# Opening normalisation of x moved beside the context's down-projection, and the key/value products of the context behind x's product 3

**Profiler page.** How to read it: one execution, slowest core, us unless ns; L and a number is a source line. 1 busy time by engine, 2 the same in 40 slices (tenths; PEclk the granted TensorE clock), 3 DMA queues, 4 the chain that set the end, 5 groups by cost and what they waited for, 6 DMA issues and landing times.

```text
span 2378.4 us, 34534 instructions
## 1 busy us (share of the span) xinstructions
PE 2249.5 (95%) x11674; PEld 1767.7 (74%) x11674; DVE 1656.3 (70%) x2752; ACT 1015.3 (43%) x1665; POOL 687.5 (29%) x418
## 2 busy tenths in 40 slices
PE   8999989999889799989999999999999999999998
PEld 5766567766568689976867688888777676888886
DVE  8775688775697677546687576676666965766765
ACT  5344633345634466545263444442242634444421
POOL 3211134211133256632101333334221023333342
PEclk9999999999999999999999999999999999999999
DMA  5421224412143245534110244436441002434463
GB/s 209 177 81 52 91 107 156 156 66 72 62 172 115 65 140 182 177 128 145 54 37 19 89 150 142 148 137 234 167 142 53 29 22 86 159 136 156 141 233 139
DMA packets 81101, 286.86 MB, mean 121 GB/s; under 512 B 9009, under 2 KB 11218, under 8 KB 80564
## 3 DMA queue, kind: packets, MB, share of 16 engines
q1 hardware_dynamic: 80948, 284.95, 35.0%
HBM read 282.82 MB, written 2.10 MB: 120 GB/s over the span
## 4 chain that ended last, share of the span: by engine, by line
PE 50%; DVE 3%; issue 1%; ACT 1%; DVEq 0%; ACTq 0%
PE banks L1207 6%; PE banks L1205 6%; PE banks L1201 6%; PE banks L1224 3%; PE banks L1230 3%; PE banks L1223 3%; PE banks L890 3%; PE banks L891 3%; PE banks L895 3%; PE banks L1049 2%; PE banks L1079 2%; PE banks L1068 2%; PE banks L912 1%; PE banks L907 1%; PE banks L908 1%
## 5 line engine op out<-in xcount | busy, mean ns | idle before, releaser
L1528 ACT ACTIVATE wh_t<-ring 128x1024 fp32r<-128x1024 f32 x264 | 279.0, 1058 | 496.9 <-PE banks L1207 298.0
L2014 DVE TENSOR_TENSOR wl_t<-ring,wh_t 128x512 fp32r<-128x512 f32 x264 | 203.2, 771 | 286.4 <-ACT wh_t L1528 281.8
L2371 POOL TENSOR_TENSOR wl_t<-ring,wh_t 128x512 fp32r<-128x512 f32 x132 | 223.0, 1692 | 466.5 <-ACT wh_t L1528 445.0
L2403 POOL TENSOR_TENSOR wl_t<-ring,wh_t 128x512 fp32r<-128x512 f32 x132 | 236.3, 1791 | 420.1 <-ACT wh_t L1528 420.0
L2338 POOL TENSOR_TENSOR wl_t<-ring,wh_t 128x512 fp32r<-128x512 f32 x72 | 119.0, 1655 | 459.9 <-ACT wh_t L1288 443.9
L1207 PE MATMUL banks<-xl_t,wh_t 128*128 128x512 f32 (+1 forms) x960 | 203.0, 354 | 0.0
L1201 PE MATMUL banks<-xh_t,wh_t 128*128 128x512 f32 (+1 forms) x960 | 203.0, 354 | 0.0
L1205 PE MATMUL banks<-xh_t,wl_t 128*128 128x512 f32 (+1 forms) x960 | 203.0, 354 | 0.0
L1223 PE MATMUL banks<-gh_t,wh_t 128*128 128x512 f32 (+1 forms) x528 | 180.6, 354 | 1.0 <-ACT wh_t L1528 1.0
L1224 PE MATMUL banks<-gl_t,wh_t 128*128 128x512 f32 (+1 forms) x528 | 180.3, 354 | 0.0
L1207 PEld LDWEIGHTS banks<-xl_t,wh_t 128*128 128x128 f32 x960 | 161.4, 189 | 25.0
(11 more groups left out here) (396 smaller groups left out, 4584.9 us busy)
## 6 DMA issues: line engine op xcount, KB each, us to landing
ring<-w_d SPq DMA_DIRECT2D x338, 512.0 KB, 4.0
m_t<-wmod_d SPq DMA_DIRECT2D x160, 512.0 KB, 3.5
qh_t<-tables_d SPq DMA_DIRECT2D x6, 512.0 KB, 4.8
m_t<-tables_d SPq DMA_DIRECT2D x6, 512.0 KB, 6.1
par<-p_d SPq DMA_DIRECT2D x4, 696.0 KB, 5.5
x_t<-x_in_d SPq DMA_DIRECT2D x4, 512.0 KB, 7.0
big<-tables_d SPq DMA_DIRECT2D x2, 1024.0 KB
out_d<-x_t SPq DMA_DIRECT2D x4, 512.0 KB, 2.8
```

The source lines that it names most:

```text
L1528: nc.scalar.activation(WH[j % 2], slot2(j), ACT.Copy).then_inc(sm2["w2_hi"], 1)
L2014: nc.vector.tensor_tensor(WL[j % 2][:, 512:1024], slot2(j)[:, 512:1024], WH[j % 2][:, 512:1024].bitcast(F32), ALU.subtract).then_inc(sm2[" ...
L2371: pool.tensor_tensor(WL[j % 2][:, 0:512], slot2(j)[:, 0:512], WH[j % 2][:, 0:512].bitcast(F32), ALU.subtract).then_inc(sm2["w2_lo_a"], 1)
L2403: pool.tensor_tensor(WL[q % 2][:, 0:512], slot2(24 + q)[:, 0:512], WH[q % 2][:, 0:512].bitcast(F32), ALU.subtract).then_inc(sm2["w2_lo_a"], 1)
```

**Old kernel.**

| what | value |
|---|---|
| median of 3 runs | 2384.81 us (2381.87 to 2386.2) |
| the profiled execution | 2380.27 us, its span 2378.4 us |
| busy share of the span | PE 95%, DVE 70%, ACT 43%, POOL 29% |
| mean granted clock of TensorE | 0.989 of full speed |
| context's layer / kv / x's layers | from 698 / 1041 / 1069 us to 1041 / 1069 / 2378 us |

**Task.**

```
for i in range(2):                               # layers of the second block
    last = i == 1
    hx = rmsnorm(x, g_pre_mix[i]) * (1 + sc1) + sh1
    hc = rmsnorm(ctx, g_pre_mix[i]) * (1 + csc1) + csh1
    px = hx @ w_in[i]
    pc = hc @ (w_in[i][:, K0:F0] if last else w_in[i])   # last: keys, values only
    # attention of x over keys and values of ctx and x; Fourier and long-filter mixing
    x = x + ga1 * rmsnorm(mix_x, g_post_mix[i])
    if not last: ctx = ctx + cga1 * rmsnorm(mix_c, g_post_mix[i])
    x = x + ga2 * rmsnorm(conv_ffn(fx, ...), g_post_ffn[i])
    if not last: ctx = ctx + cga2 * rmsnorm(conv_ffn(fc, ...), g_post_ffn[i])
```

**Modification.** x's opening normalisation for layer 0 is taken out of x's run and laid into the last 8 chunks of the context's down-projection (`x_early`, with the squares in a buffer `HX` of its own, and its modulation in `mdx`); x's first two slots are split at the end of it (`x_high`, `x_low`). The kv work is taken from between the runs into x's products 1 to 4: its sum behind the pair, both products behind product 3, its heads behind product 4. The ring holds kv's two slots behind x's slots 0 to 3 (`KV_AT`), and slots 4 and 5 are split behind them. The filter layers keep their places as steps. The layer parameters `par2` of layer 0 are loaded once for context and x; of layer 1 kv loads the ten columns that it uses. The loop over x's layers is written out on every engine. Two `fill` calls go.

```diff
-LINK_DVE2 = {True: 49, False: 70}
+LINK_DVE2 = {True: 51, False: 70}
 START2 = dict(g_ready=2, z2_added=1)
...
+        HX = [m_t[:, c * 512:(c + 1) * 512] for c in range(KD)]
+        kvh_t, kvl_t = sb("kvh_t", 28672, 2048, F32R), sb("kvl_t", 45056, 2048, F32R)
+        XN = [y_t[:, c * LC:(c + 1) * LC] for c in range(KD)]
+        XNQ = [y_t[:, 2048 + c * LC:2048 + (c + 1) * LC] for c in range(KD)]
+        XNH = [kvh_t[:, c * LC:(c + 1) * LC] for c in range(KD)]
+        XNL = [kvl_t[:, c * LC:(c + 1) * LC] for c in range(KD)]
+        KVV, KSQ = kh_t[:, 1536:1536 + LC], kh_t[:, 1792:1792 + LC]
...
+        KV_AT = W2N + 4
+        def place(is_ctx, l, j):
+            if is_ctx:
+                return j
+            return W2N + j if l == 0 and j < 4 else W2N + 2 + l * W2N + j
+        def landed_at(n):
+            return w_landed[n % R2], 16 * (DEPTH * W1N // R1 + n // R2 + 1)
         def at2_of(is_ctx, l):
...
+                if first:
+                    sp.wait_ge(*at2("acc2", 0))
+                else:
+                    if not is_ctx:
+                        sp.wait_ge(*at2("conv2", 0))
+                    sp.dma_start(par2[:], p2[layer]).then_inc(sm2["loaded2"], 16)
+                    if not is_ctx:
+                        sp.wait_ge(*at2("x2_updated_a", 0))
+                        sp.wait_ge(*at2("x2_updated_b", 0))
                 sp.dma_start(cs_t[:].rearrange("p (a t) -> p a t", a=2)[:, :, 0:n], rope2[:, :, 0:n] if not is_ctx else rope2[:, :, T:T + n]).then_inc(sm2["loaded_f"], 16)
                 sp.dma_start(big[:, 22 * n:22 * n + 512 * b], tab[6][:, 0:512 * b]).then_inc(sm2["loaded_f"], 16)
                 sp.dma_start(v["ZT"], tab[7][0:33, 0:n]).then_inc(sm2["loaded_f"], 16)
                 if is_ctx:
                     sp.wait_ge(*later_mod(0, 0))
+                if first:
+                    sp.wait_ge(*at2("x2_updated_a", 0))
+                    sp.wait_ge(*at2("x2_updated_b", 0))
+                    sp.wait_ge(*at2("xl2", KD))
                 for i, dst in ((0, TABC), (1, TABS)):
                     sp.dma_start(dst[:, 0:half], tab[i][:, 0:half]).then_inc(sm2["tables_f"], 16)
+                if first:
+                    for j in range(2):
+                        sp.wait_ge(*after_ctx("w2_lo_a", KV_AT + j - R2 + 1))
+                        sp.wait_ge(*after_ctx("w2_lo_b", KV_AT + j - R2 + 1))
+                        sp.dma_start(RING2[(KV_AT + j) % R2], w2[W2N + j]).then_inc(landed_at(KV_AT + j)[0], 16)
                 for j in range(R2, 12):
...
-            sp.wait_ge(sm2["conv2"], PC["conv2"])
-            sp.dma_start(par2[:], p2[1]).then_inc(sk["kv_loaded"], 16)
-            for j in range(2):
-                sp.wait_ge(*after_ctx("w2_lo_a", W2N + j - R2 + 1))
-                sp.wait_ge(*after_ctx("w2_lo_b", W2N + j - R2 + 1))
-                sp.dma_start(RING2[(W2N + j) % R2], w2[W2N + j]).then_inc(w_landed[(W2N + j) % R2], 16)
-            with sp.Fori(0, DEPTH) as l:
+            sp.dma_start(kvp[:, 0:8], p2[1][:, P_GPM:P_GPM + 8]).then_inc(sk["kv_loaded"], 16)
+            sp.dma_start(kvp[:, 8:10], p2[1][:, P_GQ:P_GK + 1]).then_inc(sk["kv_loaded"], 16)
+            for l in range(DEPTH):
                 loads2(False, l)
...
-                sum_begin(0)
-                for c in range(KD):
-                    pe.wait_ge(*at2("x2_squared", c + 1))
-                    mm = pe.matmul(ps[2][:, 0:n], ones, v["H"][c], start=c == 0, stop=c == KD - 1)
-                mm.then_inc(sm2["x2_summed"], 1)
-                fill(3 if is_ctx else 6)
...
                     pe.wait_ge(*at2("flt_sin", 2))
+                    if first:
+                        pe.wait_ge(sk["kv_done"], 2)
...
+                def kv_product(j):
+                    pe.wait_ge(*after_ctx("w2_hi", KV_AT + j + 1))
+                    pe.wait_ge(*after_ctx("w2_lo_a", KV_AT + j + 1))
+                    pe.wait_ge(*after_ctx("w2_lo_b", KV_AT + j + 1))
+                    for k in range(KD):
+                        pe.wait_ge(sk["kv_xl"], k + 1)
+                        o = slice(k * P, (k + 1) * P)
+                        pe.matmul(ps[6 + j][:, 0:LC], WH[j][:, o], XNH[k], start=k == 0, stop=False)
+                        pe.matmul(ps[6 + j][:, 0:LC], WH[j][:, o], XNL[k], start=False, stop=False)
+                        mm = pe.matmul(ps[6 + j][:, 0:LC], WL[j][:, o], XNH[k], start=False, stop=k == KD - 1)
+                    mm.then_inc(sk["kv_acc"], 1)
+                def kv_heads():
+                    pe.wait_ge(sk["kv_taken"], 1)
+                    for b in range(2):
+                        mm = pe.transpose(ps[4][:, b * P:(b + 1) * P], KVV[:, b * P:(b + 1) * P], ident)
+                    mm.then_inc(sk["kv_tr"], 1)
+                    pe.wait_ge(sk["kv_ksq"], 1)
+                    pe.matmul(ps[5][:, 0:LC], bd, KSQ, start=True, stop=True).then_inc(sk["kv_ksum"], 1)
+                if first:
+                    between.update({1: [kv_sum], 2: [lambda: filter_layer(0)],
+                                    3: [lambda: kv_product(0), lambda: kv_product(1), lambda: filter_layer(1), lambda: head_sum(0)], 4: [kv_heads]})
...
+                    if not (is_ctx and which):
+                        fill(4 if is_ctx else 7)
...
+                    if is_ctx and c == 2:
+                        for i in range(KD):
+                            pe.wait_ge(*at_x("x2_squared", i + 1))
+                            mm = pe.matmul(ps[3], ones, HX[i], start=i == 0, stop=i == KD - 1)
+                        mm.then_inc(sm2["x2_summed"], 1)
                 z_sum(1)
...
+            for l in range(DEPTH):
                 run2(False, l)
...
+                def x_high(j):
+                    act.wait_ge(*landed_at(W2N + j))
+                    act.wait_ge(*at2(*(("down_used", 20) if j == 0 else ("acc2", 80))))
+                    nc.scalar.activation(WH[j], RING2[(W2N + j) % R2], ACT.Copy).then_inc(sm2["w2_hi"], 1)
+                def x_early(c):
+                    if c < 2:
+                        for i in range(4 * c, 4 * c + 4):
+                            nc.scalar.activation(HX[i], X[i], ACT.Square).then_inc(sm2["x2_squared"], 1)
+                    elif c == 3:
+                        act.wait_ge(*at_x("x2_summed", 1))
+                        nc.scalar.activation(RSTD[1], ps[3], ACT.Ln, bias=eps, scale=1.0 / D).then_inc(sm2["sum2_read"], 1)
+                        act.wait_ge(*at2("sum2_read", 9))
+                        nc.scalar.activation(RSTD[1], RSTD[1], ACT.Exp, scale=-0.5).then_inc(sm2["rstd2"], 1)
+                    elif c in (4, 5):
+                        for i in range(4 * c - 16, 4 * c - 12):
+                            act.wait_ge(*at_x("xs2", i + 1))
+                            nc.scalar.activation(XH[i], HX[i], ACT.Identity, bias=mdx[:, i:i + 1]).then_inc(sm2["xh2"], 1)
...
+                if first:
+                    kv_squares()
+                else:
+                    pre_norm(0, 0, SH1)
...
+                if first:
+                    between.update({1: [kv_rstd, kv_xh], 2: [lambda: kv_high(0), lambda: head_square(0)],
+                                    3: [lambda: kv_high(1), lambda: filter_sin(0), lambda: w_high(4), kv_value, lambda: w_high(5), kv_key,
+                                        lambda: head_square(1)],
+                                    4: [lambda: head_square(2), lambda: filter_sin(1), lambda: nc.scalar.preload_act_table_set(LNEXP),
+                                        kv_krstd, lambda: head_rstd(0)]})
...
+                    if is_ctx and c == KD - 1:
+                        x_high(0)
                     z_square(1, 72 + c)
-                rstd(8, "z2_summed", 2, D, v["RSTD"][0])
+                    if is_ctx:
+                        x_early(c)
+                if is_ctx:
+                    x_high(1)
+                rstd(9 if is_ctx else 8, "z2_summed", 2, D, v["RSTD"][0])
...
+                def all_gains():
+                    if first:
+                        dve.wait_ge(sk["kv_xl"], KD)
+                    gains(0 if is_ctx else l, v["which"], link).then_inc(sm2["md_ready"], 1)
+                    dve.wait_ge(*at2("md_ready", 1))
+                    if not is_ctx:
+                        nc.vector.tensor_copy(KALL[:, 0:LC], KCS[:, l * LC:(l + 1) * LC])
+                        nc.vector.tensor_copy(VALL[:, 0:LC], VCS[:, l * LC:(l + 1) * LC])
...
+                if is_ctx:
+                    link(nc.vector.tensor_copy(mdx[:], mods[:, 0:32].rearrange("p (c w) -> p c w", w=2)[:, :, 0]))
+                    link(nc.vector.scalar_tensor_tensor(mdx[:, 8:16], mdx[:, 8:16], 1.0, par2[:, P_GPM:P_GPM + 8], ALU.add, ALU.mult))
...
+                def x_low(j):
+                    dve.wait_ge(*after_ctx("w2_hi", W2N + j + 1))
+                    nc.vector.tensor_tensor(WL[j][:, 512:1024], RING2[(W2N + j) % R2][:, 512:1024], WH[j][:, 512:1024].bitcast(F32),
```

(48 more changed lines are left out.)

202 lines of the change are left out of this document (90 added, 112 removed).

**Forecast.** TensorE, busy in 95% of the span, was taken as the bound. Gains of 35.2 and 0.9 less costs of 7.15, 0.6, 11.5, 0.35 and 0.8 make 15.7 us: 2384.8 - 15.7 = 2369.1, range 2363 to 2376.

**Effect.** New time over old: 0.9954, so close to no change.

The changed kernel took 2371.22 us (median of 6 runs, 2370.83 to 2374.08), the kernel before 2381.99 beside it (6 runs, 2379.28 to 2386.2): a ratio of 0.9954, interval 0.9944 to 0.9965, so 8 to 13 us faster. The forecast was 2369.1 in 2363 to 2376. The profiled executions went from 2380.27 to 2371.18, 9.1 us less, where the sum of the forecast had 15.7. The direction and the large term were right; about 7 us of costs were missed.

What follows compares the result with a forecast made beforehand.

Steps and rivals of the forecast that it cites:

- Step 1: Seam between the context's down-projection and x's first product pair: shrinks from 38.5 to about 3.3 us, gain 35.2.
- Step 2: x's sum moved into the context's down-projection, where TensorE is full: 16 matmuls lengthen it, cost 7.15 us.
- Step 3: Side work of ScalarE, VectorE and GpSimd in the down-projection: mostly hidden, cost 0.6 us, bounds 0 and 11.
- Step 4: kv work inside x's products 1 to 5: cost 11.5 us, including a 1.6 us wait ahead of kv's second product.
- Step 6: Two added VectorE instructions at the start of the context's run, where TensorE waits for that engine: cost 0.35 us.
- Step 7: Layer loops written out, removing VectorE's "issue" gap between x's layers: gain 0.9 us, bounds 0.3 and 1.4.
- Step 8: Lower TensorE clock after the stops at the new seam and in the kv work: cost 0.8 us, bounds 0 and 3.
- A: Rival: everything hides, no stalls or clock loss, full gain between layers; 19.2 us gained, 2365.6 us; chance 0.12.
- B: Rival: kv chain late more than once, three 2 us waits; 4.4 us less gain, 2373.5 us; chance 0.10.
- C: Rival: down-projection doesn't hide the side work, in-order ScalarE holding weight copies; 10.5 us more, 2379.6 us; chance 0.07.
- D: Rival: x's pair still starts only after the context's final update; 7 us less gain, 2376 us; chance 0.04.
- E: Rival: slower, clock falls in the seam's stop and stays down through x's first products; about 2391 us; chance 0.03.

Runs made afterwards that it cites:

- e2: The changed kernel with the early normalisation's reciprocal root left in PSUM, so VectorE's early scalings have one SBUF input; 2372.22 us.
- e3: The changed kernel with VectorE's 16 early instructions at most two in a row instead of four; down-projection 74.32 us, from 75.71.
- e7: The changed kernel with the edits of e2, e3 and e4, and x's first two products taken one by one; 2363.37 us, ratio 0.9923.
- e4: The changed kernel with VectorE's `all_gains` moved behind product 6; stop ahead of kv's second product 0.5 us, from 2.4.
- e8: The changed kernel with five idle matmuls in each of two TensorE stops, ahead of x's pair and kv's second product; 2369.49 us.
- e5: The changed kernel with nine idle matmuls in each of the two stops that e8 fills; seam to filter_out 54.76 us against 55.32.

**Why the prediction was right, and where it wasn't.**

The time came near, 2371.22 for 2369.1, and part of that is luck. The forecast took 15.7 us off 2384.81, the median of three runs; beside the changed kernel the kernel before took 2381.99. The gain by the medians is 10.8 us (8 to 13), by the profiled executions 9.1, so the sum was too large by 5 to 7 us, and only 2.1 of it shows in the forecast time. Of the signs that the prediction named, the wait of 1 to 3 us ahead of kv's second product (2.4), the one sum in the down-projection (7.03) and the end of the "issue" gap came. Not so the gaps under 0.5 at its slots (1.3 for `wl_t`) and the 48 us to filter_out (51.7), and two signs of being wrong showed: over 3 us of half speed behind T, and a new stop in x's layers.

- Step 1 (seam, 35.2): right, 34.9. The slot named as the last one was the last one.
- Step 2 (sum, 7.15): right, 7.03 as a group. It can't be hidden where TensorE is full.
- Step 3 (side work, 0.6): mis-sized; it measured 3.4 (10.38 less 7.03). ScalarE's part was worked out slot by slot and came as forecast (0.3). VectorE's 16 instructions were listed with their durations, but its queue was never followed the same way. Its low halves of the weight slots stand behind four stretched instructions: 2.2 us of waits and the slow first matmuls behind each. e2 and e3 take 0.85 and 1.39 of it by themselves, both together (e7) 2.15. The 1.2 that is left is partly the 0.8 of new waits that e7 still shows, and partly seen in no wait.
- Step 4 (kv work, 11.5): the terms of TensorE were right within 0.5, the wait was mis-sized, 2.4 instead of 1.6. The queue was read right, up to the instruction that is late; but `all_gains` was counted at 1.5 and took 2.2 (its copy alone 1.30 against GpSimd), and one instruction of `filter_arg` took 1.67 for 0.68. It is the same stretching as in step 3. filter_out did not wait, so the slack held.
- Step 5 (DMA, 0): right, no wait for a transfer.
- Step 6 (0.35): right; the stop of 8.01 us at the context's pair became 8.4.
- Step 7 (loops, gain 0.9): wrong, a loss of 0.5. The gap went; what moved into it met GpSimd and grew from 0.64 and 0.40 to 1.29 and 1.40, so 0.3 was gained at the gap, and the written-out layers lost 0.3 and 0.5 elsewhere, for a cause that is open. The step took the same instructions to run the same way. The rule of the Trainium skill that it cites, with a gain nearer to 0.4, was the better guide to the gap, and bears on steps 3 and 4, where I had not used it.
- Step 8 (clock, 0.8): mis-sized, 3.0, the end of its range. I gave half a loss to one stop; both stops paid a whole one.
- The rivals: A is out with 3.4 + 2.4 + 3.0 of costs. B's amount (4.4 more) is near the truth, but not its mechanism, as the kv chain was late once. C had 10.5 more in the down-projection; 2.8 came, and most of it through VectorE's queue, not ScalarE's as C had it. D is out, the pair did not wait for the final update. E is out as a loss, though its sign was there: half speed ended after some 3 us each time (6 in e4).

The misses add up to 7.2 us: 2.6 in the down-projection, 0.3 at the seam, 2.9 behind it, 1.4 in x's layers. 15.7 less 7.2 is 8.5 (its 0.35 of step 6 lies ahead of the first column, which itself lost 0.3), and with the 0.7 by which the profiled execution began its context part earlier, 9.2, the difference of the two spans.

**What to carry to other kernels.**

Work out every engine that gets side work slot by slot, with what stands behind it in the queue, not only the one that looks tight; and take durations from a place where the neighbour engine is as busy as it will be. Where VectorE works beside a busy GpSimd, keep one tensor input in PSUM or put no more than two long instructions ahead of one that TensorE waits for. A stop of 2.4 us may cost 1.5 more in clock; before shortening it by anything clever, ask whether the first unit of work behind it needs all that it waits for, and if a stop must stay, fill it with a little less than its length.

**What the runs showed of the hardware.**

- `scalar_tensor_tensor` of 128x512 with two SBUF inputs takes 0.74 us beside an idle GpSimd and up to 1.77 to 1.85 beside its subtractions; with one input in PSUM at most 0.746 in the same place, and GpSimd's low half beside it 1.30 instead of 1.74.
- Small instructions stretch too: beside GpSimd's low halves a 128x48 copy took 1.29 us and four 128x8 ones 1.40, where they took 0.64 and 0.40 as those halves ended.
- Two stops of TensorE of 2.4 to 2.45 us were each followed by a granted clock of 0.50 (1.2 GHz) for about 3 us, 1.5 us of loss each. The same stop left it at 1.00 in e3, and one fell to 6 us at 0.50 in e4. Ten short matmul records in each stop kept it at 1.00 in e8, eighteen in e5.
- Writing the loop out removed 1.76 us of "issue" on VectorE between its two turns, and brought nothing to the kernel (ratio 1.0002).
